# Casting the dense weights ahead into kept copies, with the half exchange on TensorE and a moved scratch area

**Profile.** How to read it: one execution, slowest core, us unless ns; L and a number is a source line. 1 busy time by engine, 2 the same in 40 slices (tenths; PEclk the granted TensorE clock), 3 DMA queues, 4 the chain that set the end, 5 groups by cost and what they waited for, 6 DMA issues and landing times.

```text
span 2761.7 us, 47128 instructions; the slowest of 8 cores (2740.7 to 2761.7 us)
## 1 busy us (share of the span) xinstructions
PE 2389.4 (87%) x17599; PEld 1277.3 (46%) x17936; DVE 1411.5 (51%) x3257; ACT 1423.9 (52%) x3020; POOL 309.8 (11%) x683
## 2 busy tenths in 40 slices
PE   2768887887899889998899999998899988998697
PEld 1344443444444445454454555544555454554243
DVE  4556554465556644655646455465443674223542
ACT  1253554146633666256742678536786267765311
POOL 3021111011100211002100011001100021002100
PEclk8888998999999999999999999999999999999899
DMA  9866588973453424525454343534343442234333
GB/s 162 215 136 183 125 180 168 254 194 104 119 166 123 161 79 142 180 91 168 109 157 136 103 154 117 154 129 137 92 119 106 148 154 85 85 100 145 115 130 122
DMA packets 185492, 382.92 MB, mean 139 GB/s; under 512 B 90672, under 2 KB 97712, under 8 KB 185264
## 3 DMA queue, kind: packets, MB, share of 16 engines
q1 hardware_dynamic: 157584, 286.99, 33.9%
q0 software_dynamic: 12560, 37.84, 8.9%
q10 hardware_dynamic: 15120, 55.06, 6.1%
HBM read 346.88 MB, written 48.76 MB: 143 GB/s over the span
## 4 chain that ended last, share of the span: by engine, by line
PE 68%; DVE 14%; DMA 7%; issue 5%; ACT 4%; POOL 2%; SPq 0%; DVEq 0%; ACTq 0%; POOLq 0%
PE psb L147 39%; PE pss L147 16%; PE pso L147 11%; DVE TH L127 3%; DMA UT<-UA 2%; ACT P L155 2%; DMA KC<-KS 1%; DVE OXA L123 1%; DVE RT L119 1%; ACT junk L155 1%; DVE H L119 1%; DMA UTBF<-OXA 1%; DVE UTBF L119 1%; POOL RS L119 1%; PE psb L151 1%
## 5 line engine op out<-in xcount | busy, mean ns | idle before, releaser
L155 ACT ACTIVATE P<-pss 128x512 bf16<-128x512 f32 (+1 forms) x1728 | 880.7, 529 | 476.3 <-PE pss L147 436.9
L147 PE MATMUL psb<-UTBF,WB 128*128 128x512 bf16 (+1 forms) x3276 | 872.4, 381 | 33.8 <-DVE TH L127 16.3
L147 PEld LDWEIGHTS psb<-UTBF,WB 128*128 128x128 bf16 x3392 | 307.2, 99 | 295.3 <-DVE TH L127 17.4
L147 PE MATMUL pss<-QS,KE 128*128 128x512 bf16 (+3 forms) x1071 | 396.1, 372 | 49.1 <-ACT P L155 46.8
L147 PE MATMUL psb<-WB,AT 128*128 128x512 bf16 x1351 | 369.0, 385 | 9.3 <-DVE UTBF L115 4.7
L147 PEld LDWEIGHTS pso<-VV,P 128*128 128x128 bf16 x4224 | 277.6, 100 | 213.9 <-issue 16.2
L147 PE MATMUL pso<-VV,P 128*128 128x65 bf16 x4224 | 321.4, 196 | 16.9 <-ACT P L155 10.3
L127 DVE SCALAR_TENSOR_TENSOR TH<-TH,psb 128x512 f32<-128x512 f32 x176 | 120.5, 685 | 275.1 <-ACT TH L155 274.1
L123 POOL TENSOR_SCALAR SUMS<-SUMS 128x1 f32<-128x1 f32 x194 | 59.2, 305 | 1557.9 <-ACT junk L155 1551.0
L155 ACT ACTIVATE TH<-psb 128x512 f32<-128x512 f32 x176 | 104.9, 596 | 180.7 <-PE psb L147 175.0
L127 DVE SCALAR_TENSOR_TENSOR AT<-psb,TH 128x512 bf16<-128x512 f32 x176 | 121.3, 689 | 143.2 <-PE psb L147 141.2
(11 more groups left out here) (222 smaller groups left out, 2931.2 us busy)
## 6 DMA issues: line engine op xcount, KB each, us to landing
WB<-keep_b SPq DMA_DIRECT2D x322, 512.0 KB, 3.5
WA<-keep_a ACTq DMA_DIRECT2D x105, 512.0 KB, 4.7
WB<-wb POOLq DMA_DIRECT2D x46, 512.0 KB, 7.8
keep_b<-WB SPq DMA_DIRECT2D x46, 512.0 KB, 8.7
H<-x SPq DMA_DIRECT2D x32, 512.0 KB, 6.7
out<-FO SPq DMA_DIRECT2D x32, 512.0 KB, 5.0
XT<-x SPq DMA_DIRECT2D x28, 512.0 KB, 4.6
gpost<-gpost SPq DMA_DIRECT2D x24, 512.0 KB, 6.8
```

Of the source, the lines that this page charges most:

```text
L147: return self.carry(self.eng.matmul(*a, **k))
L155: return self.carry(self.eng.activation(**k))
```

**Old kernel.**

- median of 3 runs (lowest to highest): 2761.7 us (2758.52 to 2762.67)
- the profiled execution: 2762.71 us
- its span, slowest core (range of the eight): 2761.7 us (2740.7 to 2761.7)
- PE busy: 2389.4 us (87%)
- ACT busy: 1423.9 us (52%)
- DVE busy: 1411.5 us (51%)
- POOL busy: 309.8 us (11%)
- mean granted clock, slowest core: 0.946
- casts WB<-wb: 46, 512.0 KB each, median 7.8 us to landing
- stores keep_b<-WB: 46, 512.0 KB each, median 8.7 us to landing
- loads WB<-keep_b: 322, 512.0 KB each, median 3.5 us to landing

**Reference program.**

```python
def reference(x, mem, positions, ...):                      # x: 8 x 4096 x 1024 f32, one layer
    u = rmsnorm(x, norm_mix_pre)
    bg, cg, xin, q, kc, vc, ksl, vsl, kw, vw, gl = split(u @ w_in)
    y_conv = bg * causal_conv3(cg * xin, conv_w)
    # attention: 8 heads of 64, 2 KV groups
    k_cmp = rope(silu(blocks(kc + pe_kc) @ w1_kc) @ w2_kc)   # blocks of 32, stride 16, hidden 256
    v_cmp = silu(blocks(vc + pe_vc) @ w1_vc) @ w2_vc
    q, ksl, kw = rope(q), rope(ksl), rope(kw)
    o = g0 * attend(q, k_cmp, v_cmp) + g1 * attend(q, 16 selected blocks of 64 of ksl, vsl) \
      + g2 * attend(q, window of 512 of kw, vw)             # g = sigmoid(gl)
    h = x + rmsnorm(concat(rmsnorm(y_conv), rmsnorm(o)) @ w_out)
    # cross attention: 4 heads of 256 over 256 memory tokens
    h = h + rmsnorm(cross(rmsnorm(h) @ w_q_x, rmsnorm(mem) @ w_kv_x) @ w_o_x)
    g, up = split(rmsnorm(h) @ w_gate_up)                   # 2 x 2816
    return h + rmsnorm((silu(g) * up) @ w_down)
```

**Change tried.** Dense weights are cast by GpSimd's queue from device memory straight into the kept copy in device memory, up to nine slots ahead of their use, and SyncE loads every dense tile from there, the first time too; the 46 stores go. In the first chunk the exchange of partition halves is one matmul with a rolled identity (`halves`) and two VectorE copies for each of keys and values; later chunks keep the transfers. The rotation's output buffers RO lie behind the padding, clear of the convolution's buffers, so the convolution no longer waits for the moves at its start. The load of the memory tokens is issued after the first chunk's third rotation in place of the first.

```diff
@@ -157,6 +157,7 @@
 
 NA, NB = 4, 5
 LOOK = 3
+AHEAD = 9
 ALL = 16 * 64 // CH
 ROPES = (("k1", "k2"), ("qa1", "qa2"), ("qb1", "qb2"))
 PROJ_SLOT = dict(qa1=("qa", 0), qa2=("qa", 1), qb1=("qb", 0), qb2=("qb", 1), k1=("kk", 0), k2=("kk", 1), kc=("kcv", 0), vc=("kcv", 1))
...
@@ -218,6 +219,8 @@
         add(8 * MM_US, "proj", c, blk)
     for tt in range(4):
         add(1.1, "vg", c, tt)
+        if c == 0 and tt in (1, 2):
+            add(0.2, "swap", tt - 1)
     add(0.0, "sines", c)
     for blk in ("k1", "k2"):
         add(8 * MM_US, "proj", c, blk)
...
@@ -559,7 +562,12 @@
     ring_of = {use: name for name in "AB" for use in slot_order[name]}
     kept = set()
     first_loads = [use for name in "AB" for use in slot_order[name] if not (slot_source(name, use) in kept or kept.add(slot_source(name, use)))]
-    first_load = set(first_loads)
+    first_load = {use for use in first_loads if ring_of[use] == "A" or use[0] == "kvx"}
+    casts = [use for use in first_loads if ring_of[use] == "B" and use[0] != "kvx"]
+    cast_next = {}
+    for i, use in enumerate(casts):
+        k = slot_order["B"].index(use)
+        cast_next.setdefault(slot_end[slot_order["B"][k - AHEAD]] if k >= AHEAD + 8 else calm + 8 * i, []).append(use)
 
     es = ExitStack()
     with es:
...
@@ -580,7 +588,7 @@
         O = ring("O", [psum("pso%d" % i) for i in range(2)])
         B = ring("B", [psum("psb%d" % i) for i in range(4)])
 
-        shift = sb("shift_s", [128, 224], BF16); ident = shift[:, 96:224]; mean = sb("mean", [128, 1], BF16)
+        shift = sb("shift_s", [128, 352], BF16); ident, halves = shift[:, 96:224], shift[:, 224:352]; mean = sb("mean", [128, 1], BF16)
         tri = sb("tri_s", [128, 256], BF16); cmpb = sb("cmpb_s", [128, CH], BF16)
         pat = sb("pat_s", [128, 256], F32)
         cols = sb("cols_s", [128, 4], F32); gcols = sb("gcols_s", [128, 40], F32); cw = sb("cw_s", [128, 12], F32)
...
@@ -618,9 +626,9 @@
         st_r = ExitStack()
         with st_r:
             COS = sb("COS", [128, CH + 32], F32, st_r); SIN = sb("SIN", [128, CH + 32], F32, st_r)
-            RO = [[sb("RO%d%d" % (i, j), [128, CH], BF16, st_r) for j in range(2)] for i in range(2)]
             HTH = sb("HTH", [128, 64], F32, st_r); HU = sb("HU", [128, 64], F32, st_r); KR = sb("KR", [128, 64], F32, st_r)
             sb("room_r", [128, 768], F32, st_r)
+            RO = [[sb("RO%d%d" % (i, j), [128, CH], BF16, st_r) for j in range(2)] for i in range(2)]
             RT = [sb("RT%d" % i, [128, CH + 32], F32, st_r) for i in range(4)]
             ANGI = RT[1][:, :].bitcast(I32); POSI = RT[1][:, 0:CH].bitcast(I32)
         st_v = ExitStack()
...
@@ -739,6 +747,11 @@
             ins.then_inc(*ev.up("pe_mm", "mm", "hid", c, kv, hc))
             pe_used("hid", c, kv, hc)
 
+        def pe_swap(kv):
+            ps = pe_bank(front(kv), "swap", kv)
+            pe.wait_ge(*ev.at("kc_even", 0, kv))
+            pe.matmul(ps[:, 0:256], halves, KS[kv][:, :, :].rearrange("p f b -> p (f b)"), start=True, stop=True).then_inc(*ev.up("pe_mm", "mm", "swap", kv))
+
         def pe_vg(c, tt):
             pe_weights("vg", c, tt)
             if (c, tt) == (0, 0):
...
@@ -1034,7 +1049,7 @@
             kv = ("kc", "vc").index(blk)
             ps = front(kv).of("proj", c, blk)
             act.wait_ge(*ev.at("mm", "proj", c, blk))
-            act.wait_ge(*ev.at("kc_hist", c, kv))
+            act.wait_ge(*(ev.at("kc_hist", c, kv) if c > 0 else ev.at("filled")))
             t4 = ps[:, :].rearrange("p (b f two) -> p two f b", f=8, two=2)
             if c > 0:
                 act.wait_ge(*ev.at("kc_moved", c - 1, kv))
...
@@ -1084,7 +1099,7 @@
                 if ct > 0:
                     act.wait_ge(*ev.at("bank_read", "conv", c, ct - 1, 1))
                 else:
-                    act.wait_ge(*ev.at("moved", c, 2))
+                    act.wait_ge(*ev.at("roped", c, 2, 1))
                 act.activation(out=XIN[:, :], in_=front(3 * ct).of("conv", c, ct, 0)[:, :], func=AF.Copy).then_inc(
                     *ev.up("act_xin", "bank_read", "conv", c, ct, 0))
             if u == 2:
...
@@ -1295,6 +1310,8 @@
                 for use in slot_next.get(n, ()):
                     if use in first_load:
                         pool_load(use)
+                for use in cast_next.get(n, ()):
+                    pool_keep(use)
                 if n == calm:
                     borrowed(pool, "KE0", "KE1")
                     for dst in (KE[0][64:128, CH:S], KE[1][0:64, CH:S]):
...
@@ -1376,6 +1393,12 @@
                 sp.wait_ge(*ev.at("mm", "qx", c, 7, 3))
             sp.dma_start_transpose(out=UTB[:, :, tt * 128:(tt + 1) * 128], in_=OXA[tt][:, :]).then_inc(*ev.up("ox_tile%d" % tt, "turned", "ox", c, tt, by=16))
 
+        def pool_keep(use):
+            i, row = casts.index(use), slot_source("B", use)[1]
+            if i >= 14:
+                pool.wait_ge(*ev.at("w", *casts[i - 14]))
+            pool.dma_start(out=keep_d["wb"][row], in_=w_d["wb"][row]).then_inc(*ev.up("cast_row%d" % (i % 14), "kept", "wb", row, by=16))
+
         def sp_keep(use):
             array, row = slot_source(ring_of[use], use)
             sp.wait_ge(*ev.at("w", *use))
...
@@ -1397,9 +1420,6 @@
                     if use in first_load and use not in stored_uses and slot_source(name, use)[0] != "wm":
                         stored_uses.add(use)
                         sp_keep(use)
-                if stage == "rope" and a == [0, 0]:
-                    for t in range(2):
-                        sp.dma_start(out=MM[:, t, :], in_=mem_d[t * 128:(t + 1) * 128, :]).then_inc(*ev.up("mem%d" % t, "mem", t, by=16))
                 if n == calm:
                     sp.dma_start(out=pat[:], in_=pat_d).then_inc(*ev.up("pat", "pat", by=16))
                 if stage == "score" and a == ["win", 0, tiles("win", 0)[0]]:
...
@@ -1417,11 +1437,13 @@
                     sp.wait_ge(*ev.at("mixed", a[1], 3))
                     sp.wait_ge(*ev.at("mm", "ysum", a[1]))
                     sp_pos(a[1] + 1)
-                elif stage == "proj" and a[1] in ("kc", "vc"):
+                elif stage == "proj" and a[1] in ("kc", "vc") and a[0] > 0:
                     sp_even_odd(*a)
                 elif stage == "rope":
                     sp_rope(*a)
                     if a == [0, 2]:
+                        for t in range(2):
+                            sp.dma_start(out=MM[:, t, :], in_=mem_d[t * 128:(t + 1) * 128, :]).then_inc(*ev.up("mem%d" % t, "mem", t, by=16))
                         for use in slot_order["A"][:9]:
                             sp_keep(use)
                 elif stage == "gain" and a[0] in ("x", "f") and a[2] == 3:
...
@@ -1515,8 +1537,13 @@
                 dve.wait_ge(*ev.at("mm", "hid", c - 1, kv, 1))
                 dve.wait_ge(*ev.at("kc_moved", c - 1, kv))
                 dve.tensor_copy(KC[kv][:, :, :, 0], KC[kv][:, :, :, 32]).then_inc(*ev.up("dve_hist", "kc_hist", c, kv))
-            else:
-                ev.also("dve_filled", "kc_hist", c, kv)
+
+        def dve_swap(kv):
+            ps = front(kv).of("swap", kv)[:, 0:256].rearrange("p (f b) -> p f b", f=8)
+            dve.wait_ge(*ev.at("mm", "swap", kv))
+            dve.tensor_copy(KC[kv][64:128, 0, :, 1:33], ps[64:128, :, :])
+            dve.tensor_copy(KC[kv][0:64, 1, :, 1:33], ps[0:64, :, :]).then_inc(*ev.up("dve_swap", "bank_read", "swap", kv))
+            ev.also("dve_swap", "kc_moved", 0, kv)
 
         def dve_rope(c, i):
             b1, b2 = ROPES[i]
...
@@ -1581,9 +1608,7 @@
         def dve_cproj(c, ct, u):
             z = ZC[ct % 2]
             if u == 1:
-                if ct == 0:
-                    dve.wait_ge(*ev.at("moved", c, 2))
-                elif ct >= 2:
+                if ct >= 2:
                     dve.wait_ge(*ev.at("tap", c, ct - 2, 0))
                 dve.wait_ge(*ev.at("bank_read", "conv", c, ct, 0))
                 dve.wait_ge(*ev.at("mm", "conv", c, ct, 1))
...
@@ -1600,6 +1625,8 @@
                     dve.scalar_tensor_tensor(out=TAP[:, :], in0=z[:, kk:kk + 512], scalar=cw[:, ct * 3 + kk:ct * 3 + kk + 1], in1=TAP[:, :],
                                              op0=ALU.mult, op1=ALU.add).then_inc(*ev.up("dve_conv", "tap", c, ct, kk))
             elif u == 2:
+                if ct == 1:
+                    dve.wait_ge(*ev.at("moved", c, 2))
                 dve.wait_ge(*ev.at("tap", c, ct, 0))
                 dve.wait_ge(*ev.at("mm", "conv", c, ct, 2))
                 dve.tensor_tensor(Y[:, ct, :], front(3 * ct + 2).of("conv", c, ct, 2)[:, :], TAP[:, :], ALU.mult).then_inc(
...
@@ -1830,7 +1859,8 @@
     NCMP = (S - 32) // 16 + 1
     NSLC = S // 64
     p = np.arange(128)
-    shift = np.eye(128, 224, 96, dtype=np.float32)
+    eye = np.eye(128, dtype=np.float32)
+    shift = np.concatenate([np.eye(128, 224, 96, dtype=np.float32), np.roll(eye, 64, axis=1)], axis=1)
```

(6 more changed lines are left out.)

**Predicted.** TensorE was taken as the limit over most of the run, with gains where it idles, nearly all in the first 600 us. Terms 25 + 10 + 10 - 3 = 42 us gave about 2720 us, range 2695 to 2745.

**Effect.** Run time went up by 1.8%.

The changed kernel takes 2810.51 us against 2762.18 us: the ratio is 1.0175, 95% interval 1.0155 to 1.0195.

A forecast was written before the change was run, and what follows sets the result against it.

The forecast's parts named there:

- Opening: First exchange from KS to KC: two matmuls and four short copies replace transfers; 25 of 27.4 us of TensorE idling credited.
- No weight was missing there: Opening: weights are not the next stop; the convolution's were issued by 31 us and first used at 95 us.
- The convolution's wait for the moves of the rotated queries: ScalarE's XIN copy no longer waits for rotated queries, 63.7 us over eight chunks; 10 us credited, as weaving covers part.
- GpSimd freed of its waits for weight slots: GpSimd's queue: waits of 187.3 us for matmuls and 52.6 for stores go, freeing sums VectorE needs; 10 us credited.
- The casts' route through device memory: Dense weights: same casts between device memory places, begun earlier, reload instead of store; 3 us lost in all.
- The way to the other side: SyncE's queue: loads wait for late casts, holding back transposes and moves; 46 waits of 1.2 us cost 55; slower 0.04.

**Why the prediction was wrong.**

**The measured outcome and its main cause.** The kernel became 48 us slower where 42 us faster was forecast. With the casts alone put back to the old way (into the slot, then stored) it took 2725 us in place of 2810, ratio to the kernel before 0.987 (0.9828 to 0.9913); with the casts alone changed the kernel took 2842 us. So the dense weights' casts by way of device memory, ahead of their use, cost 80 to 85 us, and they are the whole loss. Ungated and longer on the transfer engines, they crowd out the small transfers on the chain: TensorE stood 39.91 us for the third chunk's exchange.

**Opening, forecast 25 us from the half exchange on TensorE: right.** The second group of products with KC started at 59.47 us in place of 86.06, and with the casts put back the kernel was still 28 us ahead at 466 us. No weight was missing there, as was argued from the issue times.

**The convolution's wait for the moves of the rotated queries, forecast 10 us: right as far as it was measured.** The wait is gone. The exchange, the moved rotation buffers and the later load of the memory tokens together gave 37 us where 35 were forecast; they were not run apart, and what is not the opening's came after 466 us.

**GpSimd freed of its waits for weight slots, forecast 10 us: nothing of it shows.** All but 11 of the 240 us of waits did go, but VectorE waited no less for GpSimd's normalization factors (134.5 us before its TH step where it was 136.4, and 64.0 before UA where it was 45.5). Worse, those waits had paced the casts. Without them GpSimd ran ahead of TensorE and put up to ten casts in the queue within 5 us. The prediction read a wait of an idle engine as a cost; it was the throttle of the transfer queue.

**The casts' route through device memory, forecast to cost 3 us in all: the step that failed. It cost 85 us, 28 times as much.** The prediction took the cast into device memory for the same cast and the reload for the same as the store. It had noticed that this very stretch was crowded with casts, and should have asked what longer transfers, issued earlier, cost there. What the runs show of the 85 us:
- The bursts and the long packets together, 30 us. A gate that let each cast go only when TensorE had finished the tile nine places before gave 2795 us; the gate with packets of one row gave 2781. Short packets without a gate left 2810: beside ten queued casts in short packets the exchange's 32 KB transfers still landed after 50 us.
- The lookahead, 9 us, little more than the noise: six places in place of nine, with gate and short packets, gave 2772 us.
- A rest of 47 us that stays with the route even so. Its cause is argued and not shown. The route takes 54 us more of all sixteen transfer engines, in a stretch where they are 0.73 busy on the mean and full for much of it. That more transfers can cost as much is shown from the other side: old casts with one more 512 KB copy behind each of the 46 took 121 us more of the engines and 101 us more time, with stalls of positions, transposes and moves like those of the changed kernel.

What stays open is how much of the rest is engine time. With six places ahead SyncE's queue waited 236 us for late casts, 10.5 us of it on the chain. In the kernel with more copies GpSimd waited 167 us for slots to be stored where it had been 56, so not all of its 101 us are for engine time. The added copies also stood in SyncE's queue, ahead of the moves and transposes, as the first loads do in the changed kernel; the old stores stood there too. None of these was run apart.

**The way to the other side, named at 2775 us,** had the loads in SyncE's queue wait for casts that land late, and hold back the transposes and moves behind them. The sign was that of the outcome but not the mechanism: in the changed kernel SyncE waited 4.2 us in all for casts to land. It does appear once the casts are gated and only six places ahead, as just told. In the changed kernel the transfers on the chain themselves crawled: 26.83 us for the positions, 29.51 for a tile of x, 39.91 of idle TensorE for the third chunk's exchange. The chance of 0.04 for slower was far too low for a change that sends 46 casts another way through engines that are full for much of the stretch.

**What to carry to other kernels.**

Before a wait is taken from an engine that issues transfers, ask what it paces: an engine that can run ahead fills the transfer engines' queue, and small transfers on the critical path pay; here ten casts at once stood beside 40 us of idle TensorE. Count a transfer by its time on the engines and not by its bytes alone, and expect a stretch where they are full for much of the time to pay for more of it: 46 added copies of 512 KB off the chain cost 101 us here. A throttle tied to TensorE's progress gained 15 us with long packets and 30 with short ones; set too tight, it makes the loads wait for their casts. A transfer on the chain that TensorE can do by a permuting matmul is well replaced: that gave 27 us.

**What was not expected of the hardware.**

- A casting transfer between two places in device memory is cut otherwise than one into the on-chip buffer: 16 packets of 32768 bytes and about 4.4 us each in place of 128 of 4096 bytes and 0.32 us. With one cast under way at a time the long packets took 3.2 us at the median. A view that takes every second row brings the small packets back, at medians of 0.34 to 0.38 us from 130 to 650 us, against 0.32 into the slots.
- The engines take turns between the queues' rows, one or two short packets of each other row between two long ones, so that a load of eight packets on each engine beside a queue of such casts took 40.7 us where 4.7 us is its median over the run before. Four transfers of 32 KB, in rows of 64 bytes, took 53.2 us at the median in the same place.
- An engine's busy share says little of what it moves: 0.77 with 155 GB/s after, 0.75 with 180 GB/s before.
